# Scores moved beside the weighted sums, and the joined rows turned later into another bank

## The edit

The scores of step T run after the first two eighths and directly ahead of the weighted sums of T-1. The joined rows are turned at the end of their step, ahead of the turn of the exponentials, and into the second half of score bank 0, which no group uses (the scores fill 256 of its 512 columns). So the turn of the exponentials no longer waits for the gated rows. The gate multiply runs one step later.

```diff
+        joined_ps = s_ps[0][:, 2 * P:4 * P]
...
+        gated_at = lambda n: turned_at(n) + (turned_at(n) < STEPS)
...
             pe.wait_ge(s["exp_done"], T + 1)
             wait(pe, s["copy_done"], T)
-            wait(pe, s["gated"], sum(turned_at(n) <= T for n in range(PAIRS)))
...
         def turn_joined(pe, n, T):
             pe.wait_ge(s["joined"], 3 * (n + 1))
-            wait(pe, s["copy_done"], min(T, STEPS))
+            wait(pe, s["gated"], n)
+            if T >= STEPS:
+                pe.wait_ge(s["sample_copy_done"], 3)
             for b in range(2):
-                mm = pe.transpose(t_of(b), joined[:, b * P:(b + 1) * P], t["ident"][:, :])
+                mm = pe.transpose(joined_ps[:, b * P:(b + 1) * P], joined[:, b * P:(b + 1) * P], t["ident"][:, :])
...
             for T in range(LAST):
-                if T < STEPS:
-                    score(pe, T)
                 now = eighths(T)
                 for k8 in now[:2]:
                     eighth(pe, k8)
+                if T < STEPS:
+                    score(pe, T)
                 if 0 < T <= STEPS:
                     weigh(pe, T - 1)
-                for n in at_step(T, turned_at):
-                    turn_joined(pe, n, T)
                 if T < STEPS:
                     for k8 in now[2:]:
                         eighth(pe, k8)
+                    for n in at_step(T, turned_at):
+                        turn_joined(pe, n, T)
                     turn(pe, T)
                 else:
+                    for n in at_step(T, turned_at):
+                        turn_joined(pe, n, T)
                     half = len(now) // 2 + 1
...
-            dve.tensor_tensor(t["o_a"][:, n, 0:NW], t_first[:, 0:NW], z_sb[:, :], ALU.mult).then_inc(s["gated"], 1)
+            dve.tensor_tensor(t["o_a"][:, n, 0:NW], joined_ps, z_sb[:, :], ALU.mult).then_inc(s["gated"], 1)
...
-                for n in at_step(T, turned_at):
+                for n in at_step(T, gated_at):
                     silu(dve, n + 1, z_sb[:, :], z_gate)
                     gate_joined(dve, n)
```

## The program it belongs to

```python
s = einsum('brnqhd,brnkhd->brnhqk', qb, kk) * ATTN_SCALE - slopes * dist
p = exp(s - max(s));  l = sum(p)
o = einsum('brnhqk,brnkhd->brnqhd', p, vv) / l
# head slot j of the three groups, combined by the softmax denominators:
alpha = softmax(stack(lses), axis=0)
o_a = einsum('gnth,gnthd->nthd', alpha, stack(outs))
branch_a = (o_a * silu(za)) @ w_ba
```

## Baseline

| | before |
|---|---|
| time, median of 3 runs | 794.39 us (793.35 to 805.71) |
| span of the profiled execution, slowest core (core 2) | 791.7 us |
| spans of the 8 cores | 780.5 to 791.7 us |
| TensorE matmul busy | 713.4 us (90%) |
| TensorE weight load busy | 639.7 us (81%) |
| VectorE busy | 362.9 us (46%) |
| ScalarE busy | 367.3 us (46%) |
| GpSimd busy | 164.9 us (21%) |
| granted TensorE clock, dies 0 and 1 | 0.974, 0.974 |

### Its profile

One profiled execution on the slowest core, in us unless ns is written; L12 is line 12 of the kernel. 1 busy time (PEld: TensorE's weight loads), 2 busy tenths in 40 slices (PEclk: granted clock), 3 DMA queues, 4 the chain that ended last, 5 costly groups with the idle time before them and its releaser, 6 DMA issues. The chain is left out here.

```text
span 791.7 us, 16053 instructions; the slowest of 8 cores (780.5 to 791.7 us)
## 1 busy us (share of the span) xinstructions
PE 713.4 (90%) x6483; PEld 639.7 (81%) x6483; DVE 362.9 (46%) x810; ACT 367.3 (46%) x738; POOL 164.9 (21%) x129
## 2 busy tenths in 40 slices
PE   0488899999999979999999989999989999879798
PEld 0156678799899979998888888998979888758697
DVE  0349468101001144457868532454564655435574
ACT  1336657221111455644545344665665666434550
POOL 0403562211110832332433210000000001000233
PEclk9988999999999999999999999999999999989999
DMA  8964351473224764662433226445455557795871
GB/s 235 279 189 135 93 158 43 133 242 136 62 67 130 232 199 142 202 188 63 142 85 102 79 85 187 131 134 162 140 169 145 153 146 239 215 271 180 256 261 55
DMA packets 102481, 124.00 MB, mean 157 GB/s; under 512 B 27000, under 2 KB 76472, under 8 KB 102152
## 3 DMA queue, kind: packets, MB, share of 16 engines
q1 hardware_dynamic: 101832, 122.84, 51.9%
q10 hardware_dynamic: 576, 0.14, 0.1%
HBM read 98.47 MB, written 24.48 MB: 155 GB/s over the span
## 5 line engine op out<-in xcount | busy, mean ns | idle before, releaser
L1665 PE MATMUL attention_u<-h_hi,w_hi 128*128 128x264 f32 (+3 forms) x416 | 131.5, 316 | 5.0 <-PEq L149 2.7
L1666 PE MATMUL attention_u<-h_lo,w_hi 128*128 128x264 f32 (+3 forms) x416 | 125.3, 301 | 0.0
L1667 PE MATMUL attention_u<-h_hi,w_lo 128*128 128x264 f32 (+3 forms) x416 | 124.9, 300 | 0.0
L1665 PEld LDWEIGHTS attention_u<-h_hi,w_hi 128*128 128x128 f32 x416 | 80.2, 193 | 19.2 <-issue 16.4
L855 PE MATMUL hgrn_u<-h_hi,w_hi 128*128 128x344 f32 (+3 forms) x288 | 95.5, 332 | 0.0
L857 PE MATMUL hgrn_u<-h_hi,w_lo 128*128 128x344 f32 (+3 forms) x288 | 87.4, 304 | 0.3 <-issue 0.3
L856 PE MATMUL hgrn_u<-h_lo,w_hi 128*128 128x344 f32 (+3 forms) x288 | 87.4, 303 | 0.0
L1666 PEld LDWEIGHTS attention_u<-h_lo,w_hi 128*128 128x128 f32 x416 | 80.3, 193 | 0.0
L1667 PEld LDWEIGHTS attention_u<-h_hi,w_lo 128*128 128x128 f32 x416 | 80.0, 192 | 0.0
L420 PE MATMUL project_acc<-h_hi,w_hi 128*128 128x416 f32 (+2 forms) x224 | 74.5, 333 | 0.0
L422 PE MATMUL project_acc<-h_hi,w_lo 128*128 128x416 f32 (+2 forms) x224 | 74.3, 332 | 0.0
(11 more groups left out here) (270 smaller groups left out, 1526.5 us busy)
## 6 DMA issues: line engine op xcount, KB each, us to landing
w_raw<-in_w_qkv SPq DMA_DIRECT2D x36, 512.0 KB, 4.5
project_x<-in_xT SPq DMA_DIRECT2D x8, 1032.0 KB, 9.2
project_before_h<-in_w_ada SPq DMA_DIRECT2D x4, 2048.0 KB, 18.3
w_raw<-in_w_g SPq DMA_DIRECT2D x16, 512.0 KB, 5.8
w_raw<-in_w_b SPq DMA_DIRECT2D x12, 512.0 KB, 4.4
scratch_i_rows<-project_parts SPq DMA_DIRECT2D x16, 256.0 KB, 3.6
project_w_gate<-in_w_ada SPq DMA_DIRECT2D x2, 2048.0 KB, 13.8
hgrn_past_v<-scratch_i_rows SPq DMA_DIRECT2D x16, 256.0 KB, 3.7
```

The lines of the kernel that those rows point to most:

```text
L1665: pe.matmul(to, w_hi[b][:, k, :], h_hi[:, k, c], start=(k == 0), stop=False)
L1666: pe.matmul(to, w_hi[b][:, k, :], h_lo[:, k, c], start=False, stop=False)
L1667: mm = pe.matmul(to, w_lo[b][:, k, :], h_hi[:, k, c], start=False, stop=(k == KD - 1))
```

## Timing with the edit

Run time stayed within half a per cent, up by 0.45%.

The changed kernel took 800.12 us (median of 13 runs, 795.18 to 856.84), the kernel before 794.59 us (median of 13, 793.13 to 809.17) on the same chips. The ratio is 1.0045, 95% interval 1.0026 to 1.0064, or about 3.6 us slower.

What follows compares the result with a forecast made beforehand. The prediction took TensorE to bound the kernel where the change acts. It summed 4.2 us of switches saved, less 1.2 of new waits and 0.3 absorbed, to 2.7 us gained of 794.4: 791.7 us, range 787.5 to 796.0.

Steps and rivals of the forecast that it cites:

- TensorE is the bound, so only its waits and switches count: From 505 us on TensorE is busy 40.00 of 40.00 us at full clock; time moves only with its waits and switches.
- The wait for the joined rows comes back at the head sums, about 2.2 us: Join steps: TensorE reaches the head sums 1.7 us earlier, waits about 2.2 us there, replacing 1.7 and 0.54.
- Gain near 0: Turning the joined rows later: 5.0 us in three waits go but come back at the head sums, so nearly nothing gained.
- 0.21 us from each of 20 steps, by one exit and one entry less, as the scores stand next to the weighted sums: Scores beside weighted sums: 0.12 us behind scores and 0.09 us ahead of weighted sums saved per step, 4.2 us in all.
- new waits (0.3 us each): Second step of each group-0 stage: later scores delay the squares behind the exponentials; 0.3 us, four times, 1.2 us lost.
- the 3.0 us of the whole forecast: Scores' move over all steps: 4.2 us gained from switches, less 1.2 us of new waiting.
- The sum that was forecast, 2.7 us of gain: Whole kernel: 4.2 - 1.2 - 0.3 = 2.7 us gained of 794.4.
- The strongest way to a slower time that was named: Later scores make TensorE wait 0.3 us at the head sums in all 20 steps: 6.0 us against 4.2, about 796 us.

## Afterwards

### Why the prediction was wrong: the returned wait was one piece, and the clock fell behind it

**The main cause.** The joined rows are turned in three of the 20 attention steps, the join steps. Turning them late took two waits of TensorE in a join step, 1.58 us for the joined rows and 0.54 us at the head sums of the squares, and made one of 2.58 us at the head sums, with nothing but dense matmuls behind it. There the granted clock fell: in the second join step its mean over the 4 us that follow was 0.57, where before it was 1.00 throughout the step on seven cores of eight, and most projection matmuls of that stretch started 0.29 us behind their neighbour in place of 0.16. The step grew from 10.4 us (11.1 on the eighth core) to 12.1 us on all cores. In the last join step the single wait is one of 5.0 to 6.5 us for a weight tile, and the clock was 0.50 behind it on all cores. An estimate from the steps' lengths puts the lower clock at 2.7 us of the 3.5 us lost in the attention steps: 0.3, 1.5 and 0.9 us in the three join steps. With the late turn alone, the scores left where they were, the kernel was 1.0049 times as long as before (1.0032 to 1.0066), all of the change's 1.0045; with the scores moved alone it was 1.0009 (0.9995 to 1.0022).

**"TensorE is the bound, so only its waits and switches count": right as far as it went.** What was left out is the speed it runs at behind a wait.

**"The wait for the joined rows comes back at the head sums, about 2.2 us": right in the first two join steps, and somewhat short.** Before, VectorE finished the joined rows, ScalarE then ran the gate of z, the exponentials and two squares, and VectorE the low part of the squares, for which TensorE waits. This chain took as long after as before: from the transposes that open the step to the head sums 7.63 us before (630.99 to 638.62) and 7.66 us after (627.39 to 635.05). TensorE simply stood at its end. The wait is longer than the two it replaced as TensorE comes to it sooner: 0.2 us by the transposes no longer ahead of it (2.35 us with the late turn alone) and 0.2 us by the scores' move. That this chain sets the wait was shown by putting the gate of z behind the squares on ScalarE: the wait fell to 1.9 us, and the kernel took 1.0000 times the time before (0.9982 to 1.0018). The clock still fell behind the shorter wait in the second join step, but on four cores of eight only.

**"Gain near 0" from turning the joined rows late: this step failed.** It took a wait moved from one place to another for neutral. It was nearly neutral in time waited, but it cost 0.2 us for the two transposes, which now stand behind the wait and not beside it (10.6 against 10.4 us where the clock stayed at 1.00), and 1.6 us where the clock fell (10.56 against 12.14 us in the first and second join step of core 0). The cost depends on the place. With TensorE made to wait at the old place as well, nothing else changed, the kernel was 1.0009 times as long as before (0.9991 to 1.0028). The clock still fell in the second join step, on all eight cores and to 0.85 in its mean, but it fell ahead of the head sums, where TensorE would have waited another 0.7 us, and the step took 11.2 us. The same fall behind the last wait of the step had nothing to hide in. The Trainium skill, in "TensorE: Matmul & The Clock Gate", section "Part 1: The HAM clock gate (the "warmup" mystery)", has two states of the clock, 1.2 and 2.4 GHz, and a gate that follows how busy TensorE has been; the traces agree, with a granted clock of 0.50 or 1.00 in every half microsecond of that step but those in which it changed (0.70 and 0.89). The Trainium skill, in the section "Terms" of the same page, puts the penalty at about the throttled time times 1 - K/N, where K/N is the share of the clock that is passed. With the mean granted clock in its place, an estimate for the 4.0 us behind the wait is (1 - 0.57) x 4.0 us = 1.7 us; by the comparison above the step lost 1.6.

**The last join step was not priced apart.** The forecast took the chain of the other two for it. Before, it held a wait of 0.9 to 2.4 us for the joined rows and, on six cores, one of 1.1 to 2.7 us for the low half of a weight tile (4.3 us on a seventh); after, one of 5.0 to 6.5 us for the weights. It grew from 11.1 to 13.0 us in the mean. About half of this lies behind the weights' wait: from its end to the transposes of the exponentials it took 0.8 us before, at a clock of 1.00 on six cores, and 1.88 us after, at 0.50 on all eight. With the wait at the old place put back, this stretch took 1.02 us at 1.00 on all eight cores, and the step 11.9 us. The other half lies ahead: the weights came later. Their chain waits there for a store of an earlier step's sums, which landed 5.2 to 7.3 us after the step's opening before (5.9 in the mean) and 6.4 to 7.9 us after (6.9). It landed at 6.6 to 6.9 us in the mean in every kernel that turns the joined rows late, and at 5.8 us with only the scores moved; why stays open.

**"0.21 us from each of 20 steps, by one exit and one entry less, as the scores stand next to the weighted sums": right in size, wrong in number.** Ten steps went from 9.3 to 9.1, 10.0 to 9.8 and 6.9 to 6.7 us. The join steps gained nothing: with the scores moved alone the first took 10.4 us as before, since the chain from the joined rows sets its length and TensorE only waited 0.2 us longer. And the group-2 steps went from 12.8 to 13.2 us. The prediction allowed new waits (0.3 us each) only in the second step of each group-0 stage; in the one of these without a join they came as priced (7.7 to 7.8 us, the 0.2 gained and 0.3 lost). In the group-2 steps too a unit's squares stand behind the exponentials on ScalarE: from the step's opening to the end of the squares' low part it took 7.08 us before and 7.44 after. TensorE, which before came to the head sums at 7.40 with nothing to wait for, and now would have come 0.2 us sooner, started them at 7.50. The rest of the 0.6 us lost went on slower restarts of the matmuls and on a second short stop, for the low half of a weight tile, about 9.2 us after the opening. So the scores' move was worth 0.8 us in the steps without a join, not the 3.0 us of the whole forecast, and with the scores moved alone the kernel's time can't be told from that before.

The sum that was forecast, 2.7 us of gain, thus became 3.6 us of loss: about 0.8 us gained in steps without a join, 0.5, 1.7 and 2.0 us lost in the three join steps, and 0.1 us more in steps 17 and 18. The strongest way to a slower time that was named, waits from the later scores in all steps, came true in the group-2 steps and one step of group 0 only; the one that decided wasn't among the named.

### What to carry to other kernels

Before a wait of a TensorE-bound kernel is removed, follow the chain that ended it to the next place where TensorE needs it. If the wait only moves, ask what it joins and what stands behind it. The clock may fall behind either form, two waits with matmuls between them or their sum in one piece, but slow matmuls are cheaper where another wait stands behind them: a fall cost about 0.7 us ahead of such a wait and 1.3 to 1.6 us behind the last. When work is delayed by a fraction of a microsecond on an engine that is off the path, check every place where the bounding engine meets it, in each kind of step, as a queue in order passes the delay on to whatever stands behind.

### What the runs showed of the hardware

- The granted clock fell behind waits of TensorE of some 2 us in a stream otherwise without gaps. In the second join step it fell behind the 2.6 us at the head sums on all eight cores; behind 2.35 us with the late turn alone, on all eight; behind the early 1.80 us for the joined rows on all eight with that wait put back into the change, but on five of eight with only the scores moved; behind 1.9 us with the gate of z behind the squares, on four of eight; and behind 1.57 us before, on one (11.1 us, 0.85).
- In the first join step waits of nearly the same lengths were followed by a fall far more seldom: 2.55 us on two cores of eight, 2.35 us on three, 1.85 us on two, 1.77 us on none. So the length of the wait doesn't settle it alone; what else does was not tried.
- One fall behind the last wait of a step cost 1.3 to 1.6 us over this step and the next; in one execution of one program, with the same wait, four cores took 19.7 us for both steps and four 21.2 to 21.3. One fall ahead of a later wait cost 0.7 us (10.4 to 11.1 us, with only the scores moved).
- A stop put in by hand, with all work left as it was, made the changed kernel faster: from 1.0045 to 1.0009 times the time before.
